# Router scores of the early tokens in two accumulation chains, added while they are turned

## The chip, the cores and the metric

One core of a Trainium2 chip runs the whole model in one launch. The metric is device time in microseconds, from three runs of the kernel before: 678.27, 678.55 and 678.84 us. All arithmetic named here is f32.

## The reference, cut to what matters

Two layers over 272 positions (16 meta tokens and 256 frames), model width 1024. Layer 0 mixes tokens by latent attention, layer 1 by gated linear attention; behind each mixer comes a mixture of experts with a two-step router: best of 4 groups, then the best two of its 8 experts.

```python
h = h + hier_moe(rms_norm(h, norm_ffn[i]), ...)
...
    g_logits = (t @ w_rg) + b_rg                  # 1024 x 4
    g_sel = jnp.argmax(g_logits, axis=-1)
    e_logits = ((t @ w_re) + b_re).reshape(-1, N_GROUPS, EXPERTS_PER_GROUP)   # 1024 x 32
    ...
    top_p, top_i = lax.top_k(e_prob, TOP_K)
```

So each token needs 4 + 32 = 36 scores, a sum over 1024 features, before its rows can be sent to experts.

## The kernel before, in words

Each engine has a program written out by hand in the order in which it runs; semaphores tie them together. The tokens lie in three tiles: two of 128 frames (0 and 1) and one of the 16 meta tokens (2), which is held four times over, in four quads of 32 partitions, a quarter of its features in each.

A mixer ends in `mixer_out` (TensorE): four blocks of output products (tile i, half b of the 1024 columns), each of KD = 8 products k of 128x512 (`out_product`). An f32 product shows as two records in the trace, a turning (`transpose`) as one. VectorE adds every finished block to the residual rows `h` (`mixer_added`). Work of the expert stage is put between the products of the last two blocks, those of tile 1:

- before product (1, 0, 2), the early tiles are turned into feature-major `hT` (`turn`). Early are tiles 0 and 2 in layer 0, tile 0 alone in layer 1;
- before (1, 0, 6), `logits` makes their router scores: 8 products, the 36 router columns as the stationary operand, 144 tokens (128 in layer 1) moving, added up in array columns 0 to 35 and so in partitions 0 to 35 of PSUM bank 5;
- ScalarE copies them to `lgT` in SBUF, two copies in layer 0 (the meta tokens into four quads, then the frames), one in layer 1;
- before (1, 1, 2), `logits_turned` turns them token-major into bank 6, a `transpose` per early tile, and signals `lg_turned`;
- on VectorE, `route` waits for that signal and chooses the experts of the early tiles, some twenty small operations one after the other; only behind them in its program stands the addition of the last block (1, 1).

Behind the last block TensorE turns the left half of tile 1, counts ranks of the early tokens (`ranks`, which waits for the choice), turns the right half (which waits for the addition), makes the scores of tile 1 token-major at once (`logits_by_token`), and gathers rows. VectorE then chooses for tile 1 (`route_last`), and the first expert product (`expand`, L1069) follows on the gather.

The expert weights, 4 MB a part, are loaded by SyncE's queue in a ring of slots. Its program waits for TensorE's reads. Three of its waits matter here: the last slots filled before the stage wait for `out_done` (the end of `mixer_out`); the next transfer waits for the first chunk of the first expert product (`z1_or_chunk`, L556); all others wait for the product that has read what lies in the slot.

```python
pe.wait_ge(lg_copied, 2 * l + 1)      # L751: the copies of ScalarE
pe.wait_ge(*HALF_ADDED[l])            # L752: block (1, 0) is added, its bank is free
logits_turned(ORDER[n][:-1])          # L753: the early tiles, tile 2 first in layer 0
```

Of the kernel before, what the change touches and what calls it, by code (L numbers as in the profile page):

```python
# [26 lines left out]
P = 128  # L27
D = 1024
KD = D // P
HK = KD // 2  # L30
SEQ, META = 256, 16
POS = META + SEQ
CHUNK = 64
COL = [META, META + P, 0]
WID = [P, P, META]
QUAD = 32
# [14 lines left out]
NG, EPG, NE, FE = 4, 8, 32, 256  # L51
# [13 lines left out]
ROUTER = (KD + 1) * (NG + NE)  # L65
LATE = KD * QUAD + GH + GDV // P
BY_TOKEN = 192


def constants():  # L70
# [55 lines left out]
def build(nc, a, out, ctx):  # L126
# [13 lines left out]
    def c(name):  # L140
        return cst[:, at[name][0]:at[name][1]]

    ident, ones = c("ident"), c("ones")
# [11 lines left out]
    hT = sb("hT", [P, KD, POS])  # L155
# [14 lines left out]
    wr = router[:, 0:KD * (NG + NE)].rearrange("p (k n) -> p k n", k=KD)  # L170
# [39 lines left out]
    lgT = arena[:, 2 * PART + 3 * GE * SLOTS:2 * PART + 3 * GE * SLOTS + POS]  # L210
# [73 lines left out]
    ps = ctx.enter_context(nc.psum_tensor("ps", [P, 8, 512], F32))  # L284
# [57 lines left out]
    def over(ap, n):  # L342

        return ap.unsqueeze(1).to_broadcast([ap.shape[0], n, ap.shape[1]])
# [11 lines left out]
    ORDER = [[0, 1, 2], [2, 0, 1], [0, 1, 2], [0, 1]]  # L356
# [336 lines left out]
    def _(pe):  # L693
# [34 lines left out]
        def mixer_out(l, w, ahead=None):  # L728


            n = 2 * l + 1
            for i in range(2):
                for b in range(2):
                    if ahead:
                        ahead(i, b)
                    for k in range(KD):
                        if (l, i, b) == (0, 0, 0) and k < HK:
                            continue
                        if (l, i, b, k) == (0, 0, 1, 0):
                            pe.wait_ge(meta_squared, 1)  # L740
                            quads_summed(7, 0).then_inc(quad_done, 1)
                        if (i, b, k) == (1, 0, 2):
                            for t in ORDER[n][:-1]:
                                pe.wait_ge(*H_DONE[n][t])
                                turn(t)
                        if (i, b, k) == (1, 0, 6):
                            pe.wait_ge(hT_ok, HT0[n] + NORM_TILES[n] - 1)
                            pe.wait_ge(in_moe, IN_MOE[l])
                            logits(l, 5, COL[2] if NT[l] == 3 else META, COL[1])
                        if (i, b, k) == (1, 1, 2):  # L750
                            pe.wait_ge(lg_copied, 2 * l + 1)  # L751
                            pe.wait_ge(*HALF_ADDED[l])  # L752
                            logits_turned(ORDER[n][:-1])  # L753
                        mm = out_product(l, w, i, b, k)
                    mm.then_inc(out_done, 1)

            early = ORDER[n][:-1]
            turn(1, range(HK))
            pe.wait_ge(sel_ok, 3 * l + 1)
            ranks(early, 4)  # L760
            pe.wait_ge(*H_DONE[n][1])
            turn(1, range(HK, KD))
            for b in range(2):
                pe.wait_ge(hT_ok, HT0[n] + NORM_TILES[n] + b)
                logits_by_token(l, 1, range(HK * b, HK * (b + 1)))
            pe.wait_ge(sel_ok, 3 * l + 2)
            early_gathered(l)
            unread(4, BUSY[l])

        def logits_turned(tiles):  # L770

            for i in tiles:
                o = COL[1] if i == 2 else COL[i]
                mm = pe.transpose(ps[:, 6, (NG + NE) * i:(NG + NE) * (i + 1)], lgT[0:NG + NE, o:o + P], ident[0:NG + NE, 0:NG + NE])
            mm.then_inc(lg_turned, 1)

        def logits_by_token(l, i, ks):

            for k in ks:
                at_k = (NG + NE) * k  # L780
                lo = min(at_k, ROUTER - P)
                o = BY_TOKEN - (at_k - lo)
                mm = pe.matmul(ps[:, 6, o:o + P], hT[:, k, COL[i]:COL[i] + P], router[:, lo:lo + P],
# [50 lines left out]
        def logits(l, bank, c0, c1):  # L834

            for k in range(KD):
                mm = pe.matmul(ps[0:NG + NE, bank, 0:c1 - c0], wr[:, k, :], hT[:, k, c0:c1],
                               start=k == 0, stop=k == KD - 1)
            mm.then_inc(lg_done, 1)

        def meta_product(bank, src, ks, w, width):
# [542 lines left out]
    def _(act):  # L1384
# [134 lines left out]
        def moe(l):  # L1519
            n = 2 * l + 1  # L1520
            c0 = 0 if NT[l] == 3 else META
            for i in ORDER[n][:-1]:
                if i == 2:
                    square(n, i).then_inc(meta_squared, 1)
                    meta_summed(1, 7, 0).then_inc(ffn_squared, 1)
                else:
                    square(n, i).then_inc(ffn_squared, 1)
            for i in ORDER[n]:
                if i == 1:
                    act.wait_ge(lg_done, l + 1)  # L1530
                    if l == 0:
                        act.copy(lgT[0:NG + NE, COL[1]:POS].rearrange("p (j t) -> p j t", j=4), over(ps[0:NG + NE, 5, 0:QUAD], 4))
                    act.copy(lgT[0:NG + NE, META:COL[1]], ps[0:NG + NE, 5, META - c0:COL[1] - c0]).then_inc(lg_copied, 1)
                    for b, done in ((0, HALF_ADDED[l]), (1, H_DONE[n][1])):
                        act.wait_ge(*done)
                        act.wait_ge(ffn_squared, rstd_count(n, 0))
                        ins = act.activation(junk_rows[:, 512 * b:512 * (b + 1)], h[1][:, 512 * b:512 * (b + 1)], ACT.Square,
                                             scale=D ** -0.5, accum_out=(ssq[:, 1:2], ssq_right)[b])
                    ins.then_inc(ffn_squared, 1)
            act.wait_ge(rstd_ok, rstd_count(n, 1))  # L1540
            act.activation(junk_rows, h[1], ACT.Copy, scale=rstd[:, 1:2]).then_inc(lg_copied, 1)
            act.activation(fix[0:1, 1:2], one_b[0:1], ACT.Exp)
            act.wait_ge(e_dif, l + 1)
            act.activation(E5[:, 0:NT[l], :], E5[:, 0:NT[l], :], ACT.Exp).then_inc(e_exp, 1)

            def gates_copied(K, n, back, bank):
                act.wait_ge(K.turn, n + 1)
                act.copy(back[:, c0:POS], ps[:, bank, c0:POS]).then_inc(K.turned, 1)  # L1548

            def gated(K, n):  # L1550
                act.wait_ge(K.read, 6 * n + 4)
                act.activation(hid_q, ps[:, 2, 0:FE].rearrange("p (q k) -> p q k", k=2), ACT.Silu).then_inc(K.silu, 1)  # L1552

            def hidden_copied(K, n):
                act.wait_ge(K.hid_t, n + 1)
                act.copy(flat(hidT), ps[:, 2, 0:2 * P]).then_inc(K.hid_c, 1)  # L1556

            def half_out(K, n):
                act.wait_ge(K.read, 6 * n + 5)
                act.copy(ysb[:, 0:512], ps[:, 0, :]).then_inc(K.ya, 1)  # L1560

            n0 = GROUPS * l
            for g in range(2):
                gates_copied(FAST, n0 + g, GT[g], GATES_FIRST)
            over_ = overflow(act, l)
            for g in range(GROUPS):
                gated(FAST, n0 + g)
                hidden_copied(FAST, n0 + g)
                half_out(FAST, n0 + g)
                if g < GROUPS - 2:  # L1570
                    act.wait_ge(FAST.comb, COMB0[l] + NA[l] * (g + 1))
                    gates_copied(FAST, n0 + g + 2, GT[g % 2], GATES_NEXT)
            act.wait_ge(left_done, l + 1)
            act.copy(ysb[:, 512:512 + QC], ps[:, 1, 0:QC]).then_inc(left_kept, 1)
            with act.If(over_):
                with act.Fori(0, ROUNDS) as r:
                    with act.Fori(0, GROUPS) as g:
                        n = r * GROUPS + g
                        gates_copied(OVER[l], n, GT[0], GATES_OVER)
                        gated(OVER[l], n)  # L1580
                        hidden_copied(OVER[l], n)
                        half_out(OVER[l], n)
                settled(act, l)
# [92 lines left out]
    def _(dve):  # L1676
# [226 lines left out]
        def route(l, V):  # L1903

            tiles = range(3)[V]
            nt = len(tiles)
            first = c("first")
            dve.wait_ge(lg_turned, 2 * l + 1)
            W = NG + NE
            dve.wait_ge(rstd_ok, rstd_count(2 * l + 1, 0))  # L1910
            for i in tiles:
                ins = STT(L[:, i, :], ps[:, 6, W * i:W * (i + 1)], rstd[:, i:i + 1], rb, ALU.mult, ALU.add)
# [26 lines left out]
        def route_last(l):  # L1939
# [9 lines left out]
                link(STT(out, values, most_, order, ALU.is_equal, ALU.mult))  # L1949
                link(dve.tensor_reduce(place_, out, AX.X, ALU.max))  # L1950

            dve.wait_ge(lg_turned, 2 * l + 2)
            dve.wait_ge(rstd_ok, rstd_count(2 * l + 1, 1))
            link(STT(L[:, 1, :], ps[:, 6, BY_TOKEN:BY_TOKEN + NG + NE], rstd[:, 1:2], rb, ALU.mult, ALU.add))
            link(dve.tensor_reduce(best, lg, AX.X, ALU.max))
# [353 lines left out]
```

## Time and profile before

| | |
|---|---|
| time, median of 3 runs (lowest, highest) | 678.55 us (678.27, 678.84) |
| profiled execution: span from first to last instruction | 678.5 us |
| TensorE products busy | 630.3 us (93%) |
| VectorE busy | 231.4 us (34%) |
| ScalarE busy | 128.5 us (19%) |
| read from memory | 232.15 MB, 344 GB/s over the span |
| mean granted TensorE clock | 0.975 |

The page lists no other time of the profiled execution than its span, which agrees with the median of the runs. Shares of busy time average over stages: products on TensorE are pipelined, so a busy TensorE need not be at its peak, and in the expert stages the transfers run at about 430 GB/s while it waits for them. What a stage is worth is read from its waits, and those from the timeline: each row there has the start, the length and, in brackets, how long its engine stood idle before it and what ended that. Rows of like instructions that follow one another are merged, with their count; the start of the next row on the same engine tells when the group had passed, since the drawn end of a product overlaps the next.

### The profile page before, as it was taken

The page shows a single profiled execution, that of the slowest core. Times are in us where ns is not written, and L with a number is a line of the kernel's source. Part 1 is how long each engine was busy: PE and PEld are TensorE (multiplying, and loading weights), DVE is VectorE, ACT ScalarE, POOL GpSimd, SP SyncE. Part 2 cuts the span into 40 slices and gives each one's busy share as a digit, 9 for nine tenths or more (in the row PEclk, how much of TensorE's full clock was granted, in tenths as well). Part 3 has the DMA queues.
Part 4 walks back from the last instruction along what each step waited for, and adds up shares of the span by engine and source line. Part 5 has one row for each costly group of instructions (what it writes and reads, how often), then busy time and mean ns, then how long its engine had stood idle before and what let it go on. Part 6 is the DMA issues. An engine that isn't in the chain of part 4 may idle for free.

```text
span 678.5 us, 9528 instructions
## 1 busy us (share of the span) xinstructions
PE 630.3 (93%) x4125; PEld 342.0 (50%) x4125; DVE 231.4 (34%) x486; ACT 128.5 (19%) x284; POOL 50.9 (8%) x73
## 2 busy tenths in 40 slices
PE   7999999999999997999899999999999998688677
PEld 6744876455445445345368645654644442323323
DVE  2136864145221120121055996431721121201102
ACT  2145763111010000100023323221221000000001
POOL 1134100000000000000030710010000000000000
PEclk8999999999999996999999999999999999979789
DMA  9910492949999999999992416979899999999996
GB/s 354 380 46 1 190 426 84 422 183 379 427 431 431 437 431 424 429 427 424 427 437 93 185 63 258 394 309 433 345 411 443 426 428 428 426 430 433 432 418 245
DMA packets 12831, 233.89 MB, mean 345 GB/s; under 512 B 1648, under 2 KB 3184, under 8 KB 3952
## 3 DMA queue, kind: packets, MB, share of 16 engines
q1 hardware_dynamic: 12368, 233.02, 81.8%
q8 instruction: 37, 0.61, 0.4%
q10 hardware_dynamic: 416, 0.18, 0.1%
q14 instruction: 10, 0.08, 0.0%
HBM read 232.15 MB, written 1.05 MB: 344 GB/s over the span
## 4 chain that ended last, share of the span: by engine, by line
PE 79%; DMA 15%; another core or an unknown queue 2%; ACT 1%; issue 1%; DVE 1%; SPq 0%; DVEq 0%
PE ps L1069 14%; PE ps L725 8%; PE ps L819 8%; PE ps L1293 7%; DMA mem<-in_experts 7%; DMA rows<-in_experts 7%; PE ps L1084 6%; PE ps L1110 6%; PE ps L906 4%; PE ps L1281 4%; PE ps L856 3%; PE ps L811 2%; PE ps L846 1%; DMA mem<-in_mla_w_in 1%
## 5 line engine op out<-in xcount | busy, mean ns | idle before, releaser
L1069 PE MATMUL ps<-mem,hT 128*32 128x512 f32 x896 | 107.9, 625 | 16.7 <-DMA mem<-in_experts 16.5
L2038 DVE TENSOR_TENSOR mem<-mem,ps 128x256 f32<-128x256 f32 x16 | 9.7, 608 | 181.1 <-ACT mem L1552 181.1
L1069 PEld LDWEIGHTS ps<-mem,hT 128*32 128x32 f32 x896 | 28.4, 114 | 81.0 <-issue 58.9
L819 PE MATMUL ps<-mem,rows 128*128 128x128 f32 x480 | 63.2, 290 | 5.3 <-issue 4.9
L819 PEld LDWEIGHTS ps<-mem,rows 128*128 128x128 f32 x480 | 58.6, 201 | 13.0 <-issue 10.7
L725 PE MATMUL ps<-mem,hT 128*128 128x512 f32 x128 | 57.5, 598 | 0.0
L1110 PE MATMUL ps<-hT,mem 128*128 128x512 f32 x120 | 55.7, 606 | 0.3
L1084 PE MATMUL ps<-mem 128*32 128x512 f32 x368 | 42.0, 595 | 5.8 <-ACT mem L1556 5.1
L2033 DVE TENSOR_TENSOR hT<-ps,gn 128x512 f32<-128x512 f32 x32 | 22.1, 691 | 51.7 <-PE ps L811 34.7
L1110 PEld LDWEIGHTS ps<-hT,mem 128*128 128x128 f32 x120 | 21.5, 189 | 33.4 <-issue 33.4
L725 PEld LDWEIGHTS ps<-mem,hT 128*128 128x128 f32 x128 | 23.5, 190 | 26.9 <-issue 26.8
L1552 ACT ACTIVATE mem<-ps 128x256 f32<-128x256 f32 x16 | 9.9, 618 | 106.2 <-PE ps L1069 106.2
L906 PE MATMUL ps<-mem 128*128 128x512 f32 x68 | 30.0, 597 | 0.0
L1293 PE MATMUL ps<-mem,rows 128*128 128x512 f32 x64 | 28.2, 594 | 0.0
L1548 ACT COPY mem<-ps 128x272 f32<-128x272 f32 (+1 forms) x16 | 6.1, 380 | 115.0 <-PE ps L1054 115.0
L2042 DVE COPY hT<-ps 128x512 f32<-128x512 f32 x14 | 9.7, 692 | 52.3 <-PE ps L1084 52.3
L1281 PE MATMUL ps<-hT,mem 128*128 128x272 f32 (+1 forms) x112 | 25.6, 388 | 0.0
L1084 PEld LDWEIGHTS ps<-mem 128*32 128x32 f32 x368 | 11.0, 109 | 28.7 <-issue 21.0
L1281 PEld LDWEIGHTS ps<-hT,mem 128*128 128x128 f32 x112 | 21.2, 190 | 3.7
L1293 PE MATMUL ps<-mem,hT 128*128 128x512 f32 x48 | 21.8, 594 | 0.0
L811 PE MATMUL ps<-mem,h 16*128 16x128 f32 x128 | 17.4, 311 | 4.7 <-issue 4.2
L856 PE MATMUL ps<-hT,mem 128*128 128x272 f32 x80 | 20.5, 420 | 1.0 <-DMA mem<-in_mla_w_in 1.0
(362 smaller groups left out, 761.2 us busy)
## 6 DMA issues: line engine op xcount, KB each, us to landing
mem<-in_experts SPq DMA_DIRECT2D x33, 4096.0 KB, 29.4
mem<-in_experts SPq DMA_DIRECT2D x12, 2048.0 KB, 29.3
rows<-in_experts SPq DMA_DIRECT2D x6, 4096.0 KB, 31.2
mem<-in_gla_parts SPq DMA_DIRECT2D x3, 4096.0 KB, 13.4
rows<-in_experts SPq DMA_DIRECT2D x4, 2048.0 KB, 34.3
mem<-in_mla_o SPq DMA_DIRECT2D x1, 4096.0 KB, 29.8
mem<-in_experts SPq DMA_DIRECT2D x4, 1024.0 KB, 6.0
mem<-in_gla_parts SPq DMA_DIRECT2D x2, 2048.0 KB, 44.3
```

The source lines that it names most:

```text
L725: return pe.matmul(ps[:, OUT[l][2 * i + b], :], hT[:, k, META + i * P:META + (i + 1) * P], w[:, k, b * 512:(b + 1) * 512], start=k == 0, s ...
L811: mm = pe.matmul(spot(k), h2[R, m * P:(m + 1) * P], Sg[R, 2, :], start=first and k % HK == 0, stop=not first, skip_group_check=True)
L819: mm = pe.matmul(spot(k), rows[:, k * P:(k + 1) * P], Sg[:, i, :], start=first and k % HK == 0, stop=not first, skip_group_check=True)
L856: mm = pe.matmul(ps[:, (5 + m) % 8, 0:POS], wz[:, k, m * P:(m + 1) * P], hT[:, k, :], start=k == 0, stop=k == KD - 1)
L906: mm = pe.matmul(ps[:, b, :], cT[:, k, COL[i]:COL[i] + P], w, start=m == 0, stop=k == ks[-1])
L1069: mm = pe.matmul(ps[32 * j:32 * j + 32, 2, :], xe[:, k, 32 * j:32 * j + 32], w[:, c, j, :], start=k == 0, stop=k == KD - 1)
L1084: mm = pe.matmul(ps[32 * j:32 * j + 32, b, :], hidT[:, k, 32 * j:32 * j + 32], w[:, j, k, :], start=k == 0, stop=k == 1)
L1110: pe.matmul(ps[:, ACC[i][b], :], back[:, COL[i]:COL[i] + P], ysb[:, b * 512:(b + 1) * 512], start=first, stop=True, skip_group_check=True) ...
L1281: mm = pe.matmul(b[:, 0:POS - c0], w[:, k, n * GDK:(n + 1) * GDK], hT[:, k, c0:POS], start=k == 0, stop=k == KD - 1)
L1293: mm = pe.matmul(b, rows[:, k, :], w[:, k, :], start=k == 0 and n != 2, stop=k == HK - 1, skip_group_check=True)
L1552: act.activation(hid_q, ps[:, 2, 0:FE].rearrange("p (q k) -> p q k", k=2), ACT.Silu).then_inc(K.silu, 1)
L2033: TT(xe[:, 4 * b:4 * b + 4, :], ps[:, b, :].rearrange("p (k q) -> p k q", k=4), rep(gn[:, norm_n, 4 * b:4 * b + 4], P), ALU.mult).then_inc ...
```

## The change

The 8 products of `logits` go to two places: products of even k add up in array columns 0 to 35 (PSUM partitions 0 to 35), those of odd k in columns 64 to 99 (partitions 64 to 99, `ODD` = 64). Each place has its own start and stop, and each holds the sum over half of the features.

ScalarE copies both places, so there are four copies in layer 0 and two in layer 1 before `lg_copied`.

`logits_turned` becomes a product with the identity, since two halves have to be added: the first call, before (1, 1, 2) as until now, takes rows 0 to 35 of `lgT` and starts the sum in bank 6; the second call, before (1, 1, 3), takes rows 64 to 99 and adds to it. It waits for the first (`lg_turned` is raised by both). VectorE waits for the second.

```diff
-                            logits_turned(ORDER[n][:-1])
+                            logits_turned(ORDER[n][:-1], 0)
+                        if (i, b, k) == (1, 1, 3):
+                            pe.wait_ge(lg_turned, 3 * l + 1)
+                            logits_turned(ORDER[n][:-1], ODD)
...
-        def logits_turned(tiles):
-
-            for i in tiles:
+        def logits_turned(tiles, r):
+
+            R = slice(r, r + NG + NE)
+            for n, i in enumerate(tiles):
                 o = COL[1] if i == 2 else COL[i]
-                mm = pe.transpose(ps[:, 6, (NG + NE) * i:(NG + NE) * (i + 1)], lgT[0:NG + NE, o:o + P], ident[0:NG + NE, 0:NG + NE])
+                mm = pe.matmul(ps[:, 6, (NG + NE) * i:(NG + NE) * (i + 1)], lgT[R, o:o + P], ident[R, R],
+                               start=not r and not n, stop=r == ODD, skip_group_check=True)
             mm.then_inc(lg_turned, 1)
...
         def logits(l, bank, c0, c1):
 
             for k in range(KD):
-                mm = pe.matmul(ps[0:NG + NE, bank, 0:c1 - c0], wr[:, k, :], hT[:, k, c0:c1],
-                               start=k == 0, stop=k == KD - 1)
+                o = ODD * (k % 2)
+                mm = pe.matmul(ps[o:o + NG + NE, bank, 0:c1 - c0], wr[:, k, :], hT[:, k, c0:c1],
+                               start=k < 2, stop=k >= KD - 2)
             mm.then_inc(lg_done, 1)
...
-                    if l == 0:
-                        act.copy(lgT[0:NG + NE, COL[1]:POS].rearrange("p (j t) -> p j t", j=4), over(ps[0:NG + NE, 5, 0:QUAD], 4))
-                    act.copy(lgT[0:NG + NE, META:COL[1]], ps[0:NG + NE, 5, META - c0:COL[1] - c0]).then_inc(lg_copied, 1)
+                    for R in (slice(0, NG + NE), slice(ODD, ODD + NG + NE)):
+                        if l == 0:
+                            act.copy(lgT[R, COL[1]:POS].rearrange("p (j t) -> p j t", j=4), over(ps[R, 5, 0:QUAD], 4))
+                        ins = act.copy(lgT[R, META:COL[1]], ps[R, 5, META - c0:COL[1] - c0])
+                    ins.then_inc(lg_copied, 1)
...
-            dve.wait_ge(lg_turned, 2 * l + 1)
+            dve.wait_ge(lg_turned, 3 * l + 2)
...
-            dve.wait_ge(lg_turned, 2 * l + 2)
+            dve.wait_ge(lg_turned, 3 * l + 3)
```

TensorE's program at the end of `mixer_out` in layer 0, before. L725 is an output product, L837 a score product, L774 a turning of scores (its shape is stationary columns by moving columns), L714 the turning of tile 1, L796 and L799 the ranks:

```order
L837 MATMUL ps<-hT,router 36x144 [waits in_moe,hT_ok]
L837 MATMUL ps<-hT,router 36x144 x7
L725 MATMUL ps<-mem,hT 128x512 x4
L774 MATMUL ps<-cst,mem 128x36 [waits out_add,lg_copied]
L774 MATMUL ps<-cst,mem 128x36
L725 MATMUL ps<-mem,hT 128x512 x6
L714 MATMUL ps<-cst,rows 128x128 x4
L796 MATMUL ps<-sel,before 32x32 [waits sel_ok]
L796 MATMUL ps<-sel,before 32x32 x3
L799 MATMUL ps<-sel,ones 128x32
L799 MATMUL ps<-sel,before 128x32
L714 MATMUL ps<-cst,rows 128x128 [waits out_add]
```

The same stretch after:

```order
L844 MATMUL ps<-hT,router 36x144 [waits in_moe,hT_ok]
L844 MATMUL ps<-hT,router 36x144 x7
L726 MATMUL ps<-mem,hT 128x512 x4
L779 MATMUL ps<-cst,mem 128x36 [waits out_add,lg_copied]
L779 MATMUL ps<-cst,mem 128x36
L726 MATMUL ps<-mem,hT 128x512
L779 MATMUL ps<-cst,mem 128x36 [waits lg_turned]
L779 MATMUL ps<-cst,mem 128x36
L726 MATMUL ps<-mem,hT 128x512 x5
L715 MATMUL ps<-cst,rows 128x128 x4
L802 MATMUL ps<-sel,before 32x32 [waits sel_ok]
L802 MATMUL ps<-sel,before 32x32 x3
```

The two turnings (L774) have become two products (L779), and two more stand behind one further output product, with a wait on `lg_turned`; the eight score products stand as before, now L844, and the order does not show to which columns each goes.

The same place in layer 1, TensorE, before:

```order
L837 MATMUL ps<-hT,router 36x128 [waits in_moe,hT_ok]
L837 MATMUL ps<-hT,router 36x128 x7
L725 MATMUL ps<-mem,hT 128x512 x4
L774 MATMUL ps<-cst,mem 128x36 [waits out_add,lg_copied]
L725 MATMUL ps<-mem,hT 128x512 x6
L714 MATMUL ps<-cst,rows 128x128 x4
L799 MATMUL ps<-sel,before 128x32 [waits sel_ok]
```

and after:

```order
L844 MATMUL ps<-hT,router 36x128 [waits in_moe,hT_ok]
L844 MATMUL ps<-hT,router 36x128 x7
L726 MATMUL ps<-mem,hT 128x512 x4
L779 MATMUL ps<-cst,mem 128x36 [waits out_add,lg_copied]
L726 MATMUL ps<-mem,hT 128x512
L779 MATMUL ps<-cst,mem 128x36 [waits lg_turned]
L726 MATMUL ps<-mem,hT 128x512 x5
L715 MATMUL ps<-cst,rows 128x128 x4
L805 MATMUL ps<-sel,before 128x32 [waits sel_ok]
```

Here one turning has become one product, and a second one stands one output product later.

ScalarE's program in layer 0, from the squares of tile 0 (L1393) over the copies of the scores to the squares of tile 1 (L1537), before:

```order
L1393 ACTIVATE mem,small<-rows 128x1024 [waits out_add]
L1532 COPY mem<-ps 36x128 [waits lg_done]
L1533 COPY mem<-ps 36x128
L1537 ACTIVATE mem,small<-rows 128x512 [waits ffn_squared,out_add] x2
L1541 ACTIVATE mem<-rows,small 128x1024 [waits rstd_ok]
```

and after:

```order
L1400 ACTIVATE mem,small<-rows 128x1024 [waits out_add]
L1540 COPY mem<-ps 36x128 [waits lg_done]
L1541 COPY mem<-ps 36x128
L1540 COPY mem<-ps 36x128
L1541 COPY mem<-ps 36x128
L1546 ACTIVATE mem,small<-rows 128x512 [waits ffn_squared,out_add] x2
L1550 ACTIVATE mem<-rows,small 128x1024 [waits rstd_ok]
```

Two copies have been added behind the first two; what follows them is the same.

## Rows read from the trace of the kernel before

**Rows 1.** the chain that ended last, whole span: start us, us, what

```profile
297.77 44.43 DMA rows<-in_experts
...
555.07 47.54 DMA mem<-in_experts
```

**Rows 2.** timeline, layer 0: start, length, engine, line, stationary and moving shape, [idle <-releaser]

```profile
133.37 1.04 PE L714 MATMUL ps<-cst,rows 128*128 128x128 f32 x8
...
134.24 3.60 PE L725 MATMUL ps<-mem,hT 128*128 128x512 f32 x8
...
137.77 2.15 PE L837 MATMUL ps<-hT,router 128*36 128x144 f32 x16
139.85 0.30 PEld L725 LDWEIGHTS ps<-mem,hT 128*128 128x128 f32 x2 [0.22 <-issue]
...
140.12 0.26 ACT L1533 COPY mem<-ps 36x128 f32<-36x128 f32 x1
140.38 0.19 PEld L725 LDWEIGHTS ps<-mem,hT 128*128 128x128 f32 x1 [0.24 <-issue]
140.81 0.19 PEld L725 LDWEIGHTS ps<-mem,hT 128*128 128x128 f32 x1 [0.24 <-issue]
...
143.48 0.31 PE L774 MATMUL ps<-cst,mem 36*128 36x36 f32 x2
...
143.72 5.42 PE L725 MATMUL ps<-mem,hT 128*128 128x512 f32 x12
143.83 0.42 DVE L1912 SCALAR_TENSOR_TENSOR mem<-ps,small,router 128x36 f32<-128x36 f32 x2 [1.27 <-PE ps L774]
...
148.74 0.23 DVE L1937 TENSOR_TENSOR sel<-mem 128x64 bf16<-128x64 f32 x1
...
149.18 0.69 DVE L1713 TENSOR_TENSOR rows<-rows,ps 128x512 f32<-128x512 f32 x1 [0.21 <-PE ps L725]
```

**Rows 3.** timeline, the same place in layer 1

```profile
469.24 1.94 PE L837 MATMUL ps<-hT,router 128*36 128x128 f32 x16
...
471.10 3.70 PE L725 MATMUL ps<-mem,hT 128*128 128x512 f32 x8
...
474.73 0.25 PE L774 MATMUL ps<-cst,mem 36*128 36x36 f32 x1
...
474.91 5.42 PE L725 MATMUL ps<-mem,hT 128*128 128x512 f32 x12
475.02 0.26 DVE L1912 SCALAR_TENSOR_TENSOR mem<-ps,small,router 128x36 f32<-128x36 f32 x1 [1.21 <-PE ps L774]
...
479.34 0.19 DVE L1937 TENSOR_TENSOR sel<-mem 128x32 bf16<-128x32 f32 x1
...
480.37 0.69 DVE L1713 TENSOR_TENSOR rows<-rows,ps 128x512 f32<-128x512 f32 x1 [0.83 <-PE ps L725]
```

**Rows 4.** timeline, attention: products with a 64-wide stationary on either half

```profile
84.52 0.64 PE L979 MATMUL ps<-mem 128*64 128x128 f32 x8
...
84.95 0.42 PE L981 MATMUL ps<-mem 128*64 128x128 f32 x4
...
85.17 1.09 PE L990 MATMUL ps<-mem 128*64 128x16 f32 x32
```

**Rows 5.** timeline, TensorE: products that load 128 columns, few and many moving

```profile
40.24 0.58 PE L878 MATMUL ps<-cst,mem 128*128 128x1 f32 x4
40.69 0.39 PE L880 MATMUL ps<-stack,mem 128*128 128x32 f32 x2
...
153.15 2.05 PE L819 MATMUL ps<-mem,rows 128*128 128x128 f32 x16
...
155.13 0.72 PE L811 MATMUL ps<-mem,h 16*128 16x128 f32 x8
```

**Rows 6.** us, busy by engine, clock, DMA share, GB/s of a stretch; the chunk's issue

```profile
160.00:162.00 2.00, 2.00 (x24) 0.75 (x20) 1.57 (x7) 0.00 (x0) 0.00 (x0) 1.00 0.45 74
...
160.42 1.19 SPq L556 DMA_DIRECT2D mem<-in_experts  x2
```

More of the change, by code:

```diff
@@ L67 @@
 BY_TOKEN = 192
+ODD = 64
 def constants():
```

## The prediction

> **What bounds the kernel now.** I read the chain of waits first, to see what each stage ends on. In both expert stages it ends on transfers: it goes back 44.43 us and 47.54 us through one 4 MB load each, which stood in a full queue [rows 1]. Such a stage is as long as its bytes; only the time at which its stream starts can move. That start hangs on the work before it: the last attention loads run dry, and the stream goes on only when the first expert product has read a chunk, at 160.42 us; the transfers move 74 GB/s in the two microseconds round that issue [rows 6]. So what is late before the first expert product of a layer is late at the end.
>
> Next I read the timeline of the last output block of layer 0 [rows 2] and of layer 1 [rows 3]. The reader is to see two engines side by side from the turning of the scores on. TensorE turns them (L774) and makes twelve more records of output products; VectorE chooses the experts of the early tokens from them (L1912 to L1937), and only then adds the last output half (L1713), which the next turning, the last scores, their choice and the first gather follow one after the other. In layer 0 VectorE's choice ends at 148.74 + 0.23 = 148.97 us and L1713 starts at 149.18, held 0.21 us by TensorE: that is all the slack the choice has. In layer 1 it ends at 479.34 + 0.19 = 479.53 and L1713 starts at 480.37, after 0.83 us idle.
>
> **The change part by part.** Two records make one f32 product.
>
> (a) The scores, 16 records of a 36-wide stationary. Before: 139.85 - 137.77 = 2.08 us in layer 0 [rows 2] and 471.10 - 469.24 = 1.86 in layer 1 [rows 3]. Eight records of 128 columns over the whole array take 134.24 - 133.37 = 0.87, 0.109 each [rows 2], and 16 x 0.109 = 1.74, so 0.12 of the 1.86 is start and drain; with 144 columns it is 16 x 0.109 x 144/128 + 0.12 = 2.08, as measured. So they run at the pace of the stream, one after the other. The nearest row for two chains on two column halves is L979: 8 records of 128 columns, alternating between columns 0 to 63 and 64 to 127, take 84.95 - 84.52 = 0.43 [rows 4], half of 0.87. I take half: 0.98 us less in layer 0, 0.87 less in layer 1. No gain is the other end (first rival).
>
> (b) The first turning group. Before, two records of turning take 143.72 - 143.48 = 0.24 [rows 2] and one takes 474.91 - 474.73 = 0.18 [rows 3]: 0.12 + 0.06 each. Now each is a product: two records, 4 in layer 0 and 2 in layer 1, each loading 128 columns of scores from 36 rows. No row has that. Upper bound and nearest in kind: products that load 128 columns go at 40.69 - 40.24 = 0.45 for 4 even with a single moving column, 0.112 each; 16 of them take 155.13 - 153.15 = 1.98, which is 16 x 0.112 + 0.19 [rows 5]. That gives 0.19 + 0.112n: 0.64 for 4, 0.41 for 2. Lower bound: the turning rows, 0.12 + 0.06n: 0.36 and 0.24. I take the upper, as its rows are products too: +0.40 and +0.23.
>
> (c) The second group, between products k = 2 and 3 of the last block. It costs a group (0.64; 0.41) and breaks the product stream once more. What a break costs: after the scores, the weight loads of the products stand at 139.85, 140.38, 140.81 [rows 2], so the first record takes 0.53 and the next 0.43, 0.10 lost; and 143.48 - 139.85 = 3.63 for eight is 0.53 + 7 x 0.43 + 0.09, 0.09 of drain. Together +0.83 and +0.60. Its wait for the first group costs nothing by itself: 0.53 + 0.43 = 0.96 us of product lie between.
>
> (d) Copies by ScalarE: two more in layer 0, one in layer 1. The last of two starts at 140.12 and takes 0.26; the scores had ended at 139.85 [rows 2]. With two more of 0.26 all four are done about 1.1 us after the scores, and TensorE asks for them 3.63 us after. Cost nothing; without that cover two more would cost 0.52. What is behind them on ScalarE (the squares of the last tile) waits for a VectorE sum anyway.
>
> The Trainium skill has a rule against (c): "TensorEngine Tiling (Array Packing)", Tiling Modes, says that changing the tiling mode drains TensorE. The trace agrees, at the 0.09 and 0.10 us above; without a drain the sum would be 0.2 us per layer smaller on TensorE.
>
> **The sum.** TensorE, layer 0: -0.98 + 0.40 + 0.83 = +0.25, so its last product ends 0.25 later and would let L1713 start at 149.43. But VectorE now gets the scores only after the second group. That starts at 143.48 - 0.98 + 0.64 + 0.96 + 0.09 = 144.19; its fourth record starts 0.10 + 3 x 0.112 = 0.44 later; L1912 starts 0.29 after the last record (143.48 + 0.06 against 143.83; 474.73 against 475.02 in layer 1): 144.92, against 143.83 before, 1.09 later. The choice then ends at 150.06, past the 149.43, and L1713 starts at about 150.08: **0.90 us later** than now. The choice is what is late next, and everything behind it moves along: nothing between it and the chunk issue at 160.42 waits for another engine for long.
>
> Layer 1: TensorE -0.87 + 0.23 + 0.60 = -0.04. The second group starts at 474.73 - 0.87 + 0.41 + 0.96 + 0.09 = 475.32, L1912 at 475.32 + 0.21 + 0.29 = 475.82, 0.80 later; the choice ends at 480.33, and TensorE allows L1713 at 480.33. Nothing lost, nothing won.
>
> Together +0.9 us on the profiled span of 678.5 us: **679.4 us**. The median of the runs is 678.55, the same to 0.1 us, so I don't convert.
>
> With the lower bound of (b): layer 0, TensorE -0.98 + 0.12 + 0.55 = -0.31; L1912 0.55 later, choice at 149.52, L1713 0.37 later; layer 1, TensorE -0.87 + 0.06 + 0.43 = -0.38, L1912 0.48 later, choice at 480.01, L1713 0.36 earlier. Sum 0.0: 678.5. The likeliest case's own range is 678.7 to 679.9.
>
> **The rivals.**
> *The two chains don't overlap.* Place: L837's successor. Then (a) gives back nothing and the additions stand whole: layer 0 0.90 + 0.98 = +1.88, layer 1 VectorE 0.87 later, +0.86. Together +2.7: 681.3, slower. For it: no row has a 36-wide stationary on the right half. Against: L979 is 64 wide on either half and takes half [rows 4]. It decides for "slower" from about half the overlap lost. Chance 0.07.
>
> *The weight loads of the chains are not hidden.* Both chains use all 128 rows. A load of 64 columns, 32 of them with hardly anything to stream (16 columns), shows 1.09/32 = 0.034 us [rows 4]; 16 such left open cost 0.54 per layer, on both engines: 0.9 + 1.1 = +2.0, 680.5. Against: L979 loads 64 columns for each record too and loses nothing. Chance 0.04. The Trainium skill states it as a rule: "TensorE: Matmul & The Clock Gate", Part 3, says that a weight load overlaps products in flight only where the row group differs. By that rule the overlap would go; the trace does not bear it out in L979.
>
> *The turning products are cheap*, as the lower bound of (b): 678.5. For it: 36 rows and 36 columns are little work. Against: the 0.112 us does not fall even with one moving column [rows 5]. Chance 0.20.
>
> *The switches cost more than a drain*, say 0.3 us more for each of the two groups of layer 0, the place where nothing is spare: 680.0 or a little over. The trace shows the switch to 36-row products for turnings alone. Chance 0.09.
>
> *A gain.* The scores' 1.85 us would have to arrive whole. In layer 0 VectorE's 0.21 us of slack cut it off, unless the second group were nearly free. Chance 0.03.
>
> **How the numbers follow.** My forecast has 0.57. What a measurement can tell from no change is 0.2%, 1.36 us: 679.9 and above is slower, 677.2 and below is faster. The forecast and the cheap case are "same" but for the forecast's upper tail (0.02 to 0.04); the first two rivals are slower, of the fourth some half. Faster 0.03, same 0.79, slower 0.18. The range goes from just below the cheap case, less the runs' own spread, 678.2, to 680.3; what lies outside is the first two rivals and the gain, with the tails 0.16.
>
> **What would show it.** In the profile after: the scores' 16 records from start to the next product in about 1.1 us in layer 0 and 1.0 in layer 1 (right: (a); near 2.0: the first rival; 1.5: the second). The turning groups from start to the next product: 0.64 and 0.64 in layer 0, 0.41 and 0.41 in layer 1; 0.36 and 0.24 would be the cheap case. L1912 about 1.1 us later after the start of the block in layer 0, and L1713 there no longer ended by a TensorE product but right behind the choice; in layer 1 with nearly no idle time ahead of it. The chunk issue of layer 0 0.9 us later, that of layer 1 again 0.9. I am wrong in the mechanism if L1713 of layer 0 still waits for TensorE, or if the chunk issues shift and the end doesn't.

## The result, and the profile after

In 22 runs of each kernel the changed one is slower by a ratio of 1.0016 (95% interval 1.0008 to 1.0023), about 1.1 us; with 12 more of it against 35 of the kernel before, taken for the experiments, the ratio is 1.0005 (0.9993 to 1.0017). Both lie within 0.2%. The medians are 680.59 against 678.78 us the first time and 680.58 against 680.27 the second: executions of either kernel lie between 678.3 and 681.8 us, more spread than the change moves, and part of where that comes from is shown below. The runs of either kernel fall into two groups some 1.7 to 2.0 us apart, below and above 680 us: above lie 4 of 22 before and 12 of 22 after the first time, 18 of 35 and 7 of 12 the second, while the means of the lower groups differ by 0.48 us (678.79 and 679.27) and 0.42 us (678.87 and 679.29). What the change itself does is read from the traces.

The timeline of the last block in layer 0, after, answers to [rows 2]. L844 are the scores, L726 the output products, L779 the turning products, L1921 and L1946 the first and last operation of the choice, L1722 the addition of the last block:

```profile
136.29 1.18 PE L844 MATMUL ps<-hT,router 128*36 128x144 f32 x16
...
137.39 3.70 PE L726 MATMUL ps<-mem,hT 128*128 128x512 f32 x8
...
138.11 0.26 ACT L1541 COPY mem<-ps 36x128 f32<-36x128 f32 x1
...
141.03 0.63 PE L779 MATMUL ps<-cst,mem 36*128 36x36 f32 x4
...
141.59 1.13 PE L726 MATMUL ps<-mem,hT 128*128 128x512 f32 x2
...
142.64 0.63 PE L779 MATMUL ps<-cst,mem 36*128 36x36 f32 x4
...
143.20 4.56 PE L726 MATMUL ps<-mem,hT 128*128 128x512 f32 x10
143.31 0.42 DVE L1921 SCALAR_TENSOR_TENSOR mem<-ps,small,router 128x36 f32<-128x36 f32 x2 [3.21 <-PE ps L779]
...
148.22 0.23 DVE L1946 TENSOR_TENSOR sel<-mem 128x64 bf16<-128x64 f32 x1
148.36 0.68 DVE L1722 TENSOR_TENSOR rows<-rows,ps 128x512 f32<-128x512 f32 x1
```

Behind the last product of the block TensorE goes on to the turning of tile 1 (L715), whose start is compared with that of `adj` below:

```profile
147.60 0.60 PE L715 MATMUL ps<-cst,rows 128*128 128x128 f32 x4
```

The scores take 137.39 - 136.29 = 1.10 us, where they took 2.08. Each of the two turning groups takes 141.59 - 141.03 = 143.20 - 142.64 = 0.56. L1722 has no bracket any more: VectorE did not stand idle before it, it came out of the choice. Before, TensorE ended 0.21 us of idle time there.

The same place in layer 1 answers to [rows 3]:

```profile
468.27 1.07 PE L844 MATMUL ps<-hT,router 128*36 128x128 f32 x16
...
469.27 3.70 PE L726 MATMUL ps<-mem,hT 128*128 128x512 f32 x8
...
472.90 0.41 PE L779 MATMUL ps<-cst,mem 36*128 36x36 f32 x2
...
473.24 1.12 PE L726 MATMUL ps<-mem,hT 128*128 128x512 f32 x2
...
474.75 0.26 DVE L1921 SCALAR_TENSOR_TENSOR mem<-ps,small,router 128x36 f32<-128x36 f32 x1 [2.76 <-PE ps L779]
...
479.06 0.19 DVE L1946 TENSOR_TENSOR sel<-mem 128x32 bf16<-128x32 f32 x1
...
479.24 0.69 DVE L1722 TENSOR_TENSOR rows<-rows,ps 128x512 f32<-128x512 f32 x1
```

Scores 1.00 us instead of 1.86, turning groups of 0.34, and here too L1722 now follows the choice with no idle time.

The two traces differ by 1.5 us before they come to the change, so everything is counted from issues of SyncE's queue that lie ahead of it: in layer 0 from the last loads issued in the attention, in layer 1 from the load behind the gated mixer's turnings (the row of 24 us there takes in the next load too, which waits for `out_done`; its start is what counts). After, the loads and then the first chunk of layer 0:

```profile
112.97 0.80 SPq L531 DMA_DIRECT2D mem<-in_experts  x2
...
159.60 1.19 SPq L557 DMA_DIRECT2D mem<-in_experts  x2
```

and before, whose chunk stands in [rows 6]:

```profile
114.45 0.80 SPq L530 DMA_DIRECT2D mem<-in_experts  x2
```

From the loads to the chunk: 159.60 - 112.97 = 46.63 us after, 160.42 - 114.45 = 45.97 before, **0.66 us later**. Layer 1, after:

```profile
455.48 24.08 SPq L531 DMA_DIRECT2D mem<-in_experts  x2
489.68 1.19 SPq L557 DMA_DIRECT2D mem<-in_experts  x2
```

and before:

```profile
456.44 24.25 SPq L530 DMA_DIRECT2D mem<-in_experts  x2
490.81 1.19 SPq L556 DMA_DIRECT2D mem<-in_experts  x2
```

34.20 against 34.37 us, **0.17 us earlier**. Together 0.49 us, 1.0007 of the span. The ends of the traces bear that out: the span after is 677.4 us against 678.5, 1.11 shorter, of which 1.48 were already there at the first loads. The remaining 0.37 is 0.66 - 0.17 less 0.12 in the transfers and the rest between.

The chain after still runs through loads that stood in a full queue, as in [rows 1]:

```profile
295.20 46.04 DMA rows<-in_experts
...
601.86 48.87 DMA rows<-in_experts
```

**Why two executions of one kernel differ more.** The profiled executions show two places. The first is ahead of everything that the change touches: the first 40 records of the attention's input products (L856, after the change L863), in the chain that ended last (start, length), and the stretch from 11 to 15 us (the columns are those of [rows 6], the clock is the third from the end). Before:

```profile
10.19 11.09 PE ps L856 x40
...
11.00:15.00 4.00, 4.00 (x12) 3.01 (x11) 0.74 (x5) 0.00 (x0) 0.00 (x0) 0.57 1.06 427
```

and after:

```profile
10.40 9.40 PE ps L863 x40
...
11.00:15.00 4.00, 4.00 (x19) 3.33 (x18) 0.51 (x3) 0.00 (x0) 0.00 (x0) 1.00 1.07 429
```

Before, the mean granted clock from 11 to 15 us is 0.57, so most of the stretch ran at 1.2 GHz; after, it is 1.00, 2.4 GHz throughout. The same 40 records take 11.09 us at the one and 9.40 at the other, 1.69 more; less the 0.21 by which they start later after, that is the 1.48 us. The kernel `adj` below drops there too (0.62, 11.09 us); `again`, `late`, `sum` and `grouped` do not (1.00, 9.40 to 9.43). Why one execution drops and another does not is open: before and `again` both start these records at 10.19. The second place is the last expert product. In the chain of before its second half is

```profile
661.62 1.97 PE ps L1069 x16
```

and in that of `late`, a kernel below that has the same work there,

```profile
662.40 3.54 PE ps L1069 x16
```

since in that stretch of `late` the clock was down:

```profile
662.00:666.00 4.00, 3.60 (x17) 0.79 (x18) 0.00 (x0) 0.04 (x1) 0.00 (x0) 0.57 1.03 438
```

So 1.7 us at the start and 1.6 at the end come and go from one execution to the next. The ratios are means over that, the traces tell the 0.5. Whether the two groups of the runs are these drops is not shown: a single execution of each kernel was profiled, two of the changed one, and neither of those has either drop.

### The profile page after: what moved, and what is told of

It is laid out like the page before. It is cut to its first block, busy times and chain, and to the rows that moved or that the text cites. A ratio compares the mean times of both kernels' runs of the same rounds, so it can differ in the third digit from the quotient of the medians.

```text
span 677.4 us, 9549 instructions
## 1 busy us (share of the span) xinstructions
PE 627.2 (93%) x4134; PEld 341.9 (50%) x4134; DVE 231.2 (34%) x486; ACT 129.0 (19%) x287; POOL 50.8 (7%) x73
## 3 DMA queue, kind: packets, MB, share of 16 engines
HBM read 232.15 MB, written 1.05 MB: 344 GB/s over the span
## 4 chain that ended last, share of the span: by engine, by line
PE 73%; DMA 21%; DVE 2%; issue 2%; ACT 1%; another core or an unknown queue 0%; SPq 0%; DVEq 0%
DMA rows<-in_experts 14%; PE ps L1076 12%; PE ps L1300 7%; PE ps L825 7%; PE ps L726 7%; DMA mem<-in_experts 5%; PE ps L1091 5%; PE ps L1117 5%; PE ps L913 4%; PE ps L1288 4%; PE ps L863 3%; PE ps L817 2%; PE ps L853 1%; DMA mem<-in_mla_w_in 1%; PE ps L933 1%
## 5 line engine op out<-in xcount | busy, mean ns | idle before, releaser
L1076 PE MATMUL ps<-mem,hT 128*32 128x512 f32 x896 | 104.9, 610 | 14.8 <-DMA mem<-in_experts 14.7
L825 PEld LDWEIGHTS ps<-mem,rows 128*128 128x128 f32 x480 | 60.1, 205 | 14.0 <-issue 11.6
L726 PE MATMUL ps<-mem,hT 128*128 128x512 f32 x128 | 58.0, 600 | 0.0
L726 PEld LDWEIGHTS ps<-mem,hT 128*128 128x128 f32 x128 | 23.3, 190 | 26.1 <-issue 25.9
L1565 ACT COPY mem<-ps 128x256 f32<-128x256 f32 x16 | 6.0, 372 | 78.5 <-PE ps L1085 78.5
```

The costliest lines, as they stand in the source:

```text
L726: return pe.matmul(ps[:, OUT[l][2 * i + b], :], hT[:, k, META + i * P:META + (i + 1) * P], w[:, k, b * 512:(b + 1) * 512], start=k == 0, s ...
L825: mm = pe.matmul(spot(k), rows[:, k * P:(k + 1) * P], Sg[:, i, :], start=first and k % HK == 0, stop=not first, skip_group_check=True)
L1076: mm = pe.matmul(ps[32 * j:32 * j + 32, 2, :], xe[:, k, 32 * j:32 * j + 32], w[:, c, j, :], start=k == 0, stop=k == KD - 1)
```

## The experiments

All expectations count from the trace of the kernel before and the first one after, that of `grouped` from the one of `sum` too. For each kernel the table has the time from the loads to the first chunk in layer 0 and from the load to the first chunk in layer 1, read from the queue's rows as above.

| kernel | layer 0, us | against before | layer 1, us | against before | ratio of runs (95%) |
|---|---|---|---|---|---|
| before | 45.97 | | 34.37 | | |
| the change | 46.63 | +0.66 | 34.20 | -0.17 | 1.0016 (1.0008 to 1.0023) |
| `again`, the change | 46.64 | +0.67 | 34.20 | -0.17 | 1.0005 (0.9993 to 1.0017) |
| `late` | 46.51 | +0.54 | 34.38 | +0.01 | 1.0001 (0.9988 to 1.0014) |
| `adj` | 46.00 | +0.03 | 34.13 | -0.24 | 1.0000 (0.9987 to 1.0013) |
| `sum` | 45.00 | -0.97 | 33.50 | -0.87 | 0.9973 (0.9962 to 0.9984) |
| `grouped` | 45.51 | -0.46 | 33.97 | -0.40 | none, a single run |

### again: the change once more

> The changed kernel once more, to see how its times spread and what its trace shows a second time. Theory (the choice on VectorE decides in layer 0): counted from the block of tile 1, the first chunk is issued 0.66 us later than before in layer 0 and 0.17 earlier in layer 1, so ratio about 1.0007, between 1.000 and 1.002. Rival (the clock of TensorE in the first 15 us, which differed by 1.5 us between the two profiles, and not the change, makes the times differ): executions fall into two groups about 2 us apart for either kernel, and the medians differ by how many fall into each.

0.67 later and 0.17 earlier, within 0.01 us of the first trace, while the runs went from 678.93 to 681.83 us. The change costs what the theory says. The two groups that the rival expects are there for either kernel; that the clock of the first 15 us parts them is not shown, since both profiled executions of the changed kernel kept it.

### late: the kernel before, its turning one product later

```diff
-                        if (i, b, k) == (1, 1, 2):
+                        if (i, b, k) == (1, 1, 3):
                             pe.wait_ge(lg_copied, 2 * l + 1)
                             pe.wait_ge(*HALF_ADDED[l])
                             logits_turned(ORDER[n][:-1])
```

> The kernel before with its turning of the scores one output product later and nothing else. Theory (choice on VectorE decides in layer 0): the choice starts 0.86 us later, its 0.21 us of slack in layer 0 is used up, so the first chunk there is 0.65 later; in layer 1 the 0.83 us of slack takes it, 0.0. Together +0.65 to +0.7 us, ratio 1.001. Rival (what TensorE has to do before the end of the block decides): TensorE's records are the same, so 0.0 in both layers, ratio 1.000.

The choice (L1912 to L1937) and the addition behind it, layer 0:

```profile
144.01 0.42 DVE L1912 SCALAR_TENSOR_TENSOR mem<-ps,small,router 128x36 f32<-128x36 f32 x2 [2.13 <-PE ps L774]
...
148.91 0.23 DVE L1937 TENSOR_TENSOR sel<-mem 128x64 bf16<-128x64 f32 x1
149.06 0.68 DVE L1713 TENSOR_TENSOR rows<-rows,ps 128x512 f32<-128x512 f32 x1
```

and the issues:

```profile
113.78 0.80 SPq L530 DMA_DIRECT2D mem<-in_experts  x2
...
160.29 1.19 SPq L556 DMA_DIRECT2D mem<-in_experts  x2
```

VectorE's 0.21 us of idle time ahead of L1713 is gone, and the chunk is 0.54 later with not one record more on TensorE; layer 1, with 0.83 us of slack, shows +0.01. That is the choice's theory, 0.1 us below its figure, for the most part because L1713 starts 0.08 before the drawn end of the choice and not at it. The rival expected 0.0 in both layers. The ratio of the runs could not have told the two apart.

### adj: both turning groups in one place

```diff
                             logits_turned(ORDER[n][:-1], 0)
-                        if (i, b, k) == (1, 1, 3):
                             pe.wait_ge(lg_turned, 3 * l + 1)
                             logits_turned(ORDER[n][:-1], ODD)
```

> The changed kernel with the second turning group right behind the first, where TensorE waits for its own sums. Theory (choice on VectorE): the choice starts 0.9 us earlier than in the changed kernel, so layer 0 loses 0.1 us against before instead of 0.66, and layer 1 gains about 0.2; together -0.1 us, ratio 1.000. Rival (TensorE's own records decide): they are the same but for one break of 0.2 us in each layer, which its wait for itself eats up, so the time is that of the changed kernel, ratio 1.001 to 1.002.

Both groups (L778), the product behind them (L726), the start and the end of the choice and the addition (L1721), layer 0:

```profile
142.44 1.32 PE L778 MATMUL ps<-cst,mem 36*128 36x36 f32 x8
...
143.69 5.42 PE L726 MATMUL ps<-mem,hT 128*128 128x512 f32 x12
143.79 0.42 DVE L1920 SCALAR_TENSOR_TENSOR mem<-ps,small,router 128x36 f32<-128x36 f32 x2 [2.28 <-PE ps L778]
...
148.69 0.23 DVE L1945 TENSOR_TENSOR sel<-mem 128x64 bf16<-128x64 f32 x1
...
149.14 0.69 DVE L1721 TENSOR_TENSOR rows<-rows,ps 128x512 f32<-128x512 f32 x1 [0.22 <-PE ps L726]
```

TensorE's turning of tile 1 behind the block:

```profile
148.94 0.60 PE L715 MATMUL ps<-cst,rows 128*128 128x128 f32 x4
```

and the issues:

```profile
114.38 0.80 SPq L531 DMA_DIRECT2D mem<-in_experts  x2
...
160.38 1.19 SPq L557 DMA_DIRECT2D mem<-in_experts  x2
```

The same products, only earlier, bring layer 0 back to +0.03: the choice ends at 148.92 and the addition starts 0.22 us later, held by TensorE again. `adj` has one break of the product stream fewer, but TensorE hardly gains by it: L715 starts 148.94 - 114.38 = 34.56 us behind the loads, in the changed kernel 147.60 - 112.97 = 34.63, 0.07 later, where the chunk is 0.63 later. So in the changed kernel it was the place of the second group that cost, through the choice. TensorE's wait for its own sums shows as 143.69 - 142.44 = 1.25 us for what takes 2 x 0.56 in two places, 0.13 more.

### sum: both chains, but one turning

ScalarE writes the odd half to rows 0 to 35 of a second buffer, VectorE adds it, and one `transpose` per tile stands where it stood before.

```diff
+                    for r, to in ((0, lgT), (ODD, lgB)):
+                        R, W = slice(r, r + NG + NE), slice(0, NG + NE)
+                        if l == 0:
+                            act.copy(to[W, COL[1]:POS]..., over(ps[R, 5, 0:QUAD], 4))
+                        ins = act.copy(to[W, META:COL[1]], ps[R, 5, META - c0:COL[1] - c0])
+                    ins.then_inc(lg_copied, 1)
...
+                        dve.wait_ge(lg_copied, 3 * l + 1)
+                        TT(sums, sums, lgB[...], ALU.add).then_inc(lg_copied, 1)
```

> Two chains as in the change, but ScalarE copies both halves to rows 0 to 35 and VectorE adds them in SBUF, so that the scores are turned once, as before. Theory: 0.98 us less in layer 0 and 0.87 less in layer 1, on TensorE and for the choice alike, with the addition hidden behind TensorE's four products: -1.8 us, ratio 0.9973. Rival (a gain before the expert stages is given back by the transfers): the chunk issues are 1 us earlier and the last landings are not, ratio 1.000. Rival (the addition stands in the way on VectorE): the sum of block (1, 0) or the turning is late by 0.5 us, ratio 0.9985.

Scores (L840), the addition of the halves (L1717), the turning (L776), the start of the choice and the addition of the last block, layer 0:

```profile
136.19 1.18 PE L840 MATMUL ps<-hT,router 128*36 128x144 f32 x16
...
137.29 3.70 PE L727 MATMUL ps<-mem,hT 128*128 128x512 f32 x8
...
138.30 0.42 DVE L1717 TENSOR_TENSOR mem<-mem 36x256 f32<-36x256 f32 x1 [4.16 <-ACT mem L1538]
...
140.93 0.31 PE L776 MATMUL ps<-cst,mem 36*128 36x36 f32 x2
...
141.28 0.42 DVE L1921 SCALAR_TENSOR_TENSOR mem<-ps,small,router 128x36 f32<-128x36 f32 x2 [1.27 <-PE ps L776]
...
146.62 0.69 DVE L1722 TENSOR_TENSOR rows<-rows,ps 128x512 f32<-128x512 f32 x1 [0.21 <-PE ps L727]
```

Its issues in layer 0,

```profile
112.87 0.80 SPq L532 DMA_DIRECT2D mem<-in_experts  x2
...
157.87 1.19 SPq L558 DMA_DIRECT2D mem<-in_experts  x2
```

and in layer 1:

```profile
453.58 23.38 SPq L532 DMA_DIRECT2D mem<-in_experts  x2
487.08 1.19 SPq L558 DMA_DIRECT2D mem<-in_experts  x2
```

The addition of the halves ends at 138.72, 2.2 us before the turning, so it does not stand in the way. The chunks come 0.97 and 0.87 us earlier, 1.84 in all, and the ratio is 0.9973, 1.8 us with an interval of 1.1 to 2.6: by the runs, what is won ahead of the expert stages arrives at the end. The one profiled execution shows less: its span is 2.8 us shorter, of which 1.58 were there at the first loads, so 1.2 of the 1.84 arrive; from the chunk of layer 1 to the end it takes 188.62 us against 187.69 before. Why is open. This version is shorter than the kernel before by its whole interval, and nine of its twelve runs are shorter than the shortest of `again` (678.93).

### grouped: one chain behind the other

```diff
-            for k in range(KD):
+            for k in (0, 2, 4, 6, 1, 3, 5, 7):
```

> As sum, with the products of the scores in the order k = 0, 2, 4, 6, then 1, 3, 5, 7: each chain in one piece instead of alternating. Theory (two chains pass together only while products for both column halves stand next to each other in TensorE's program): the sixteen records take about 2.0 us from start to the next product in layer 0 and 1.8 in layer 1, as in the kernel before, and the first chunks are issued as early as there, less nothing: about +45.1 us after the last attention load is issued, where sum has 44.15. Rival (each column half works off its own products, whatever the order): 1.1 and 1.0 us, as with the alternating order.

The scores and the product behind them, layer 0:

```profile
136.36 1.69 PE L840 MATMUL ps<-hT,router 128*36 128x144 f32 x16
137.98 3.70 PE L727 MATMUL ps<-mem,hT 128*128 128x512 f32 x8
```

137.98 - 136.36 = 1.62 us, and 1.47 in layer 1: neither theory. Part of the records pass together although the two chains stand apart in the program. An estimate: of sixteen records each 0.1225 apart, twelve steps make 1.47 us and 0.12 of start and drain 1.59, so some four records would have passed beside others, the second chain starting ahead of the first one's end. The chunk is 0.46 us earlier than before (the expectation counts from a load 0.85 us behind the one in the table). How far TensorE can look ahead, and on what it depends, this single run does not settle.

## Why the prediction was right

The forecast was +0.9 us, 0.13%, no change by what the runs can tell. The runs say 1.0016 and 1.0005, the traces +0.49 us, about half of it. That the first ratio, 1.1 us, comes so near to the forecast is luck, as the traces tell it: it holds 12 runs of the changed kernel above 680 us against 4 of the other. Step by step:

- (a) **Half the time for the scores**: 1.10 and 1.00 us, forecast 1.1 and 1.0. The first two rivals (no overlap, loads not hidden) fall: the 36-wide chains pass together as the 64-wide rows did [rows 4].
- (b) **The first turning group was the term that was mis-sized**: 0.56 against 0.64 in layer 0, 0.34 against 0.41 in layer 1. The step from two to four records is 0.22, the 0.112 each of [rows 5]; too large was the 0.19 of start and drain, which is 0.12 here, the figure of the turning rows. The cheap rival (0.36, 0.24) was off by more; the time came out between the two.
- (c) **The second group**: 0.56 and, in layer 1, 474.64 - 474.30 = 0.34, as (b). The break costs what was said: 142.64 - 141.59 = 1.05 from the product between the groups to the second one, 0.96 + 0.09, so the switches are no dearer than forecast (fourth rival). In (c) as in (b) the size is off, not the mechanism.
- (d) **The copies cost nothing**: four are done at 138.11 + 0.26, about 1.0 us after the scores, and TensorE asks at 141.03.
- **The choice decides in layer 0**: with the 1.48 us between the traces taken off, L1921 starts 0.96 later (forecast 1.09), L1722 0.66 later (0.90), the chunk 0.66 (0.90). Of the 0.24 too many, 0.13 come from (b) and (c), and 0.11 because the addition starts 0.09 before the drawn end of the choice, where the forecast had it 0.02 behind: the slack was 0.30 and not 0.21. `late` makes nearly the same delay (0.54) out of the kernel before without any added work, `adj` takes it away with all the products kept: shown.
- **Layer 1**: -0.17, forecast 0.0; again the smaller groups. L1722 there has no idle time ahead either, so both engines are even, as was said.
- **The transfers pass a shift on**: in the runs of `sum`, 1.8 us (1.1 to 2.6) for 1.84 at the chunks. In single traces not to the last tenth: 0.37 for 0.49 after the change, 1.2 for 1.84 in `sum`.

Wrong was one thing about the level. The sum was made on the span, 678.5 us, and that was set equal to the median of the runs. The execution profiled after the change has a span of 677.4 and a time of 679.2, 1.8 us more, and runs of the kernel before with a span of 678.5 took 680.3 us. So the profiled execution of before was one of the longer ones, with 1.7 us of clock in it, and the agreement with the median of the first three runs, 678.55, was chance. The difference between the kernels does not depend on it, the forecast of 679.4 as a level does: 678.55 times 1.0016 is 679.6, within the range of 678.2 to 680.3, but the median of the changed kernel's own runs, 680.59, lies above it, and they spread from 678.8 to 681.8.

## What to carry to other kernels

An engine's time saved ahead of a signal is worth what that signal brings forward. Here two groups of products in place of the turnings, with the break between them, used up what the scores gave on TensorE (-0.98 + 0.32 + 0.56 + 0.19 = +0.09 us in layer 0; with both in one place `adj` comes out at +0.03). And the second stood ahead of the signal on which a chain of small VectorE operations waits, with 0.3 us to spare behind it, which made the loss 0.66; put the combining of split sums on an engine that idles there (`sum`: VectorE, 0.42 us) and leave the signal where it was. And when executions differ by more than the effect, count in the traces from an event just ahead of the change; here that told 0.17 us apart and repeated within 0.01.

## What the runs showed of the hardware that was not expected

Two chains in different column halves overlap without alternating in the program, if less: 1.62 us in two pieces (a single run), 1.10 alternating, 2.08 in one chain. A product group's first record and the drain behind it cost 0.12 us with 36 moving columns and 36 rows, against 0.19 with 128 and 128, while the 0.112 us per record stays. And the granted clock fell to its lower level at 11 us in two of the profiled executions and not in the other five, with the same program up to there; it is worth 1.69 us, over three times what the change moves.
